# Router logits with the tokens stationary, two early subtractions in the norms, and one row load on another queue

## The edit

The router's product changes operands. Before, a tile of the router weights (8 columns) was loaded in TensorE and 512 tokens moved through, which gave the logits with experts on the partitions; they were copied to `lgT` and turned by four transposes. Now each 128 tokens of `H` are loaded and the 8 columns of weights move, 32 products instead of 8, and the logits come out with tokens on the partitions. All eight groups of transposes in `tokens` stand behind the products. In the norms the subtractions of tiles 0 and 1 are issued ahead of the wait for the spread deviation (`N_RSTD`). The load of the second slot's rows moves from SyncE's queue, where it stood with its wait for the scatter between granules 11 and 12, to ScalarE's queue, with the wait ahead of the first slot's `silu`.

```diff
@@ -369,7 +369,6 @@
         UTL = at("UTL", [P, PT, P], at_hl + 5632, F32R)
         small = at_hl + 11264
         rw = at("rw", [P, KT, EXPERTS], small)
-        lgT = at("lgT", [EXPERTS, S], small + 256)
         small = at_hh + 9728
         TE = ST * EXPERTS
         gt8 = at("gt8", [P, ST, EXPERTS, EXPERTS], small)
@@ -675,8 +674,6 @@
                 first = RAWS + 3
                 for g in range(first):
                     granule(g, owner[0])
-                sp.wait_ge(x_scattered, 16 * 2 * ST)
-                slot_rows(1)
                 stored = 0
                 for g in range(first, len(ORDER)):
                     s = ORDER[g][1]
@@ -806,7 +803,7 @@
 
             pool.wait_ge(x_zeroed, 16 * (SLOTS + 1))
             pool.wait_ge(ht_ready, 2 * ST)
-            pool.wait_ge(lg_ready, 6)
+            pool.wait_ge(lg_ready, 5)
             for t in range(ST):
                 for k in range(2):
                     pool.indirect_dma_start(x_rows[:, :], bass.IndirectOffsetOnAxis(ap=idx[:, k * ST + t:k * ST + t + 1], axis=0),
@@ -1243,7 +1240,9 @@
                 pe.wait_ge(rw_landed, 16)
                 for k in range(KT):
                     pe.wait_ge(h_ready, 2 * KT + k + 1)
-                    last = pe.matmul(bank[6][0:EXPERTS, :], rw[:, k, :], H[:, k, :], start=(k == 0), stop=(k == KT - 1))
+                    for t in range(ST):
+                        last = pe.matmul(bank[6][:, t * EXPERTS:(t + 1) * EXPERTS], H[:, k, t * P:(t + 1) * P], rw[:, k, :],
+                                         start=(k == 0 and t == 0), stop=(k == KT - 1 and t == ST - 1))
                 last.then_inc(lg_done, 1)
 
                 def tokens(q):
@@ -1254,21 +1253,14 @@
                         last = pe.transpose(bank[q % 6][:, k * P:(k + 1) * P], H[:, 4 * b + k, t * P:(t + 1) * P], ident)
                     last.then_inc(ht_done, 1)
 
-                for q in range(2):
+                for q in range(2 * ST):
                     tokens(q)
+
                 pe.wait_ge(lg_ready, 2)
-                for t in range(ST):
-                    last = pe.transpose(bank[7][:, t * EXPERTS:(t + 1) * EXPERTS], lgT[:, t * P:(t + 1) * P],
-                                        cst[0:EXPERTS, 0:EXPERTS])
-                last.then_inc(lg_done, 1)
-                for q in range(2, 2 * ST):
-                    tokens(q)
-
-                pe.wait_ge(lg_ready, 3)
                 ranks = bank[7][:, 64:64 + TE]
                 pe.matmul(ranks, cst[:, K_TRI:K_TRI + P], sel[:, :, :].rearrange("p t e -> p (t e)"),
                           start=True, stop=False)
-                pe.wait_ge(lg_ready, 4)
+                pe.wait_ge(lg_ready, 3)
                 pe.matmul(ranks, ones[:, :], before[:, 0:ST, :].rearrange("p t e -> p (t e)"), start=False, stop=True)
                 pe.matmul(bank[7][:, 64 + TE:64 + TE + EXPERTS], ones[:, :], before[:, ST, :], start=True, stop=True) \
                   .then_inc(lg_done, 1)
@@ -1357,7 +1349,7 @@
                         projection(g0 + k, g0 + k, s % 2, k, 3)
                         if k == 5:
                             pe.wait_ge(sg_ready, 3 * s + 3)
-                            pe.wait_ge(lg_ready, 7)
+                            pe.wait_ge(lg_ready, 6)
                             turn(0, lambda t: hot[:, t, :], ST)
                     pe.wait_ge(ys_ready, PRIMED + 2 * s)
                     pe.wait_ge(turn_head, q0 + 1)
@@ -1369,7 +1361,7 @@
                         down(g0 + KT + c, g0 + KT + c, c)
 
                 pe.wait_ge(ht_ready, 2 * ST)
-                pe.wait_ge(lg_ready, 5)
+                pe.wait_ge(lg_ready, 4)
                 for a_ in range(2):
                     for c in range(4):
                         k = 4 * a_ + c
@@ -1744,8 +1736,9 @@
                 act.activation(g12[:, 1, :], l12[:, 1, :], ACT.Exp).then_inc(gate_raised, 1)
                 for k in range(KT):
                     ahead(0, k + LEAD, D_PART)
+                act.wait_ge(x_scattered, 16 * 2 * ST)
+                act.dma_start(xs[1][:, :], x_rows[P:2 * P, :]).then_inc(xs_landed[1], 16)
                 silu(0, KT - 1)
-                act.wait_ge(x_scattered, 16 * 2 * ST)
                 for t in range(ST):
                     act.activation(H_tok[:, t, :], H_tok[:, t, :], ACT.Copy, scale=ALPHA).then_inc(h_scaled, 1)
                 with act.Fori(0, SLOTS // 2) as i:
@@ -2282,11 +2275,13 @@
                     dve.tensor_scalar(norm_diag[L][:, t * P:(t + 1) * P], ident, nst[:, 0, t:t + 1], None, ALU.mult) \
                        .then_inc(diag_ready, 1)
                 products(dve, L, N_SPREAD)
+                for k in range(2):
+                    step(dve.tensor_tensor(H[:, k, :], H[:, k, :], bank[4][:, :], ALU.subtract))
+                products(dve, L, N_RSTD)
                 for k in range(KT + 1):
                     if k < KT:
-                        step(dve.tensor_tensor(H[:, k, :], H[:, k, :], bank[4][:, :], ALU.subtract))
-                        if k == 0:
-                            products(dve, L, N_RSTD)
+                        if k >= 2:
+                            step(dve.tensor_tensor(H[:, k, :], H[:, k, :], bank[4][:, :], ALU.subtract))
                         dve.tensor_tensor(H[:, k, :], H[:, k, :], bank[3][:, :], ALU.mult).then_inc(y_ready, 1)
                     if split_ and k >= 1:
                         dve.wait_ge(h_ready, KT * (L - 1) + k)
@@ -2465,9 +2460,7 @@
                 dve.wait_ge(lg_done, 1)
                 dve.tensor_copy(iota[:, :], bank[7][:, 2 * P:3 * P]).then_inc(lg_ready, 1)
                 dve.wait_ge(lg_done, 2)
-                dve.tensor_copy(lgT[:, :], bank[6][0:EXPERTS, :]).then_inc(lg_ready, 1)
-                dve.wait_ge(lg_done, 3)
-                step(dve.tensor_copy(lg[:, :, :], bank[7][:, 0:TE].rearrange("p (t e) -> p t e", e=EXPERTS)))
+                step(dve.tensor_copy(lg[:, :, :], bank[6][:, 0:TE].rearrange("p (t e) -> p t e", e=EXPERTS)))
                 other = lg[:, :, :].unsqueeze(2).broadcast_to((P, ST, EXPERTS, EXPERTS))
                 own = lg[:, :, :].unsqueeze(3).broadcast_to((P, ST, EXPERTS, EXPERTS))
                 lower = cst[:, K_PAIR:K_TRI].rearrange("p (e j) -> p e j", j=EXPERTS)
@@ -2478,7 +2471,7 @@
                 step(dve.tensor_tensor(gt8[:, :, :, :], gt8[:, :, :, :], eq8[:, :, :, :], ALU.add))
                 step(dve.tensor_reduce(beat[:, :, :], gt8[:, :, :, :], AX.X, ALU.add))
                 dve.tensor_scalar(sel[:, :, :], beat[:, :, :], 2.0, None, ALU.is_lt).then_inc(lg_ready, 1)
-                dve.wait_ge(lg_ready, 3)
+                dve.wait_ge(lg_ready, 2)
                 for t in range(ST):
                     ins = dve.tensor_tensor(before[:, t + 1, :], before[:, t, :], sel[:, t, :], ALU.add)
                     if t < ST - 1:
@@ -2487,7 +2480,7 @@
                 for k in range(2):
                     lane.step(dve.tensor_scalar(sel12[:, k, :, :], beat[:, :, :], float(k), None, ALU.is_equal))
 
-                dve.wait_ge(lg_done, 4)
+                dve.wait_ge(lg_done, 3)
                 ranks = bank[7][:, 64:64 + TE].rearrange("p (t e) -> p t e", e=EXPERTS)
                 total = bank[7][:, 64 + TE:64 + TE + EXPERTS]
                 step(dve.tensor_copy(rank0[:, :], ranks[:, :, 0]))
```

## What the kernel has to compute

```python
def layer_norm(x, g, b):
    mu = jnp.mean(xf, -1, keepdims=True)
    var = jnp.mean(jnp.square(xf - mu), -1, keepdims=True)
    return ((xf - mu) * lax.rsqrt(var + LN_EPS) * g + b).astype(x.dtype)
...
def moe_swiglu(h, w_router, wg, wu, wd):        # h: 512 tokens x 1024, 8 experts, top 2
    logits = (h @ w_router).astype(jnp.float32)
    top_v, top_i = lax.top_k(logits, TOP_K)
    w_top = jax.nn.softmax(top_v, axis=-1)
    ...
    for e in range(N_EXPERTS):
        out = out + gate[..., e:e + 1].astype(h.dtype) * swiglu(h, wg[e], wu[e], wd[e])
...
        h = layer_norm(ALPHA * h + m, ln1_g[l], ln1_b[l])
        ...
        h = layer_norm(ALPHA * h + f, ln2_g[l], ln2_b[l])
```

## Where the time went without the edit

| | |
|---|---|
| time, median of 3 runs | 2355.13 us (2350.46 to 2360.42) |
| profiled execution: its own time, its span | 2353.95 us, 2352.1 us |
| TensorE busy | 2294.8 us (98%) |
| VectorE, ScalarE, GpSimd busy | 1459.4, 1185.2, 553.8 us (62, 50, 24%) |
| chain that ended last, by engine | PE 86%, DVE 6%, DMA 4%, ACT 2% |
| granted TensorE clock, 980 to 1016 us and 1200 to 1670 us | 0.81 and 1.00 |
| DMA moved, 1020 to 1040 us and 1040 to 1060 us | 314 and 416 GB/s |

### One profiled run, no edit

How to read it: one execution, slowest core, us unless ns; L and a number is a source line. 1 busy time by engine, 2 the same in 40 slices (tenths; PEclk the granted TensorE clock), 3 DMA queues, 4 the chain that set the end, 5 groups by cost and what they waited for, 6 DMA issues and landing times.

```text
span 2352.1 us, 30586 instructions
## 1 busy us (share of the span) xinstructions
PE 2294.8 (98%) x11059; PEld 1824.2 (78%) x11059; DVE 1459.4 (62%) x2159; ACT 1185.2 (50%) x1625; POOL 553.8 (24%) x230
## 2 busy tenths in 40 slices
PE   7999999999999999999999999999989999999998
PEld 5766777788888766688888888888866788788787
DVE  5277674621163576688889888898887572245333
ACT  4344342222233444377778777777764652334323
POOL 4212334544422221210000000000023344433342
PEclk9999999999999999999999999999998999999999
DMA  8211237823324211379999999999982233322232
GB/s 231 54 46 46 72 108 244 277 78 97 106 85 126 61 45 43 138 281 375 369 388 381 384 366 379 387 386 379 356 315 63 72 99 100 95 65 72 71 91 72
DMA packets 321096, 435.51 MB, mean 185 GB/s; under 512 B 15024, under 2 KB 259168, under 8 KB 320992
## 3 DMA queue, kind: packets, MB, share of 16 engines
q1 hardware_dynamic: 301356, 402.58, 49.1%
q10 hardware_dynamic: 17332, 23.17, 3.2%
q0 software_dynamic: 2304, 8.39, 0.9%
HBM read 409.97 MB, written 22.02 MB: 184 GB/s over the span
## 4 chain that ended last, share of the span: by engine, by line
PE 86%; DVE 6%; DMA 4%; ACT 2%; issue 1%; ACTq 0%; DVEq 0%; SPq 0%
PE bank L841 21%; PE bank L1284 18%; PE bank L845 10%; PE bank L1295 8%; PE bank L1463 6%; PE bank L1158 5%; DMA mod_raw<-in_w_mod_dram 2%; PE bank L1194 2%; PE bank L1133 2%; PE bank L1175 2%; DMA raw_m<-in_moe_wu_dram 1%; PE bank L1303 1%; DVE mod_sum L2255 1%; PE bank L1042 1%; PE bank L882 1%
## 5 line engine op out<-in xcount | busy, mean ns | idle before, releaser
L778 POOL TENSOR_TENSOR rest<-raw,head 128x1024 fp32r<-128x1024 f32 (+1 forms) x210 | 529.8, 2528 | 1025.3 <-ACT head L1593 997.2
L2543 DVE TENSOR_TENSOR rest_m<-raw_m,head_m 128x1408 fp32r<-128x1408 f32 (+1 forms) x405 | 576.4, 1458 | 86.0 <-ACT head_m L1663 81.3
L1663 ACT ACTIVATE head_m<-raw_m 128x1408 fp32r<-128x1408 f32 (+1 forms) x405 | 495.6, 1251 | 111.1 <-DMA raw_m<-in_moe_wu_dram 38.6
L1593 ACT ACTIVATE head<-raw 128x1024 fp32r<-128x1024 f32 (+1 forms) x210 | 225.7, 1077 | 247.8 <-PE bank L845 178.0
L841 PE MATMUL bank<-HH,head 128*128 128x512 f32 x760 | 307.0, 404 | 8.3 <-ACT head L1593 4.2
L841 PE MATMUL bank<-HL,head 128*128 128x512 f32 x760 | 301.2, 396 | 0.0
L1284 PE MATMUL bank<-head_m,XH 128*128 128x512 f32 x720 | 277.0, 385 | 0.7 <-DVE rest_m L2543 0.7
L1284 PE MATMUL bank<-head_m,XL 128*128 128x512 f32 x720 | 270.4, 375 | 0.0
L1284 PE MATMUL bank<-rest_m,XH 128*128 128x512 f32 x720 | 270.3, 375 | 0.0
L845 PE MATMUL bank<-HH,rest 128*128 128x512 f32 x760 | 192.7, 395 | 0.0
L841 PEld LDWEIGHTS bank<-HH,head 128*128 128x128 f32 x760 | 143.0, 188 | 49.0 <-issue 10.8
(11 more groups left out here) (459 smaller groups left out, 3845.6 us busy)
## 6 DMA issues: line engine op xcount, KB each, us to landing
raw_m<-in_moe_wg_dram SPq DMA_DIRECT2D x120, 704.0 KB, 8.0
raw_m<-in_moe_wu_dram SPq DMA_DIRECT2D x120, 704.0 KB, 7.0
raw_m<-in_moe_wd_dram SPq DMA_DIRECT2D x165, 512.0 KB, 5.2
raw<-in_w_in_dram SPq DMA_DIRECT2D x110, 512.0 KB, 4.0
raw<-in_w_o_dram SPq DMA_DIRECT2D x24, 512.0 KB, 4.0
mod_raw<-in_w_mod_dram ACTq DMA_DIRECT2D x12, 1024.0 KB, 6.6
raw<-in_ffn_wg_dram SPq DMA_DIRECT2D x22, 512.0 KB, 3.9
raw<-in_ffn_wu_dram SPq DMA_DIRECT2D x22, 512.0 KB, 3.9
```

The costliest lines, as they stand in the source:

```text
L778: pool.tensor_tensor(rest[slot][:, 0:kt, :], raw[slot][:, 0:kt, :], head[slot][:, 0:kt, :], ALU.subtract).then_inc(weights_split, 1)
L1593: act.activation(head[slot][:, 0:kt, :], raw[slot][:, 0:kt, :], ACT.Copy).then_inc(head_done, 1)
L1663: act.activation(head_m[at_ % HEADS_M][:, 0:w], raw_m[at_ % RAWS][:, 0:w], ACT.Copy) \
L2543: dve.tensor_tensor(rest_m[at_ % RAWS][:, 0:w], raw_m[at_ % RAWS][:, 0:w], head_m[at_ % HEADS_M][:, 0:w], ALU.subtract).then_inc(gran_spli ...
```

## On the chip

About level: a run takes 0.43% more time than it did.

The changed kernel takes 2364.45 us (median of 6 runs, 2361.19 to 2366.82) against 2355.56 us (6 runs, 2350.46 to 2360.42): the ratio is 1.0043, with a 95% interval of 1.0032 to 1.0054. It is slower, by 8.9 us in the medians and 10.1 us by the ratio.

What follows compares the result with a forecast made beforehand. TensorE, busy 98% of the span, was taken as the bound, so only microseconds where it waits could move. 1.2 and 0.1 us gained, 1 us lost, against 2355.13 us: predicted 2354.3 us, range 2349 to 2360.

Steps and rivals of the forecast that it cites:

- The row load, counted at 1 us lost: Second slot's rows: SyncE streams granule 12 on while the scatter drains, scatter ends about 1 us later, ScalarE waits: 1 us lost.
- The prediction's own sentence on the slower side: Scatter sharing transfer engines with granules 12 to 14 ends 4 us later, TensorE stands 8 us: 2363 us; slower's chance 0.06.
- The router, counted at 0.1 us gained: Router: 0.9 us gained without the lgT copy, against half of a 1 to 2 us later end: 0.1 us gained.
- the case that the clock rises: Router products: only if the clock stays low does the router end 1 to 2 us later; half of that was counted.
- the 3.8 us that was counted: Router: all 32 transposes ahead of the rank products make about 3.8 us, as 24 of them took 2.84 us.
- The norms, counted at 1.2 us gained: Early subtractions of 0.69 us fill VectorE's wait for the deviation: about 0.6 us in each of two norms, none in the first.

## Looking back

### Why the prediction was wrong

The measured outcome is 8.9 us slower (ratio 1.0043). The main cause is the new place of the second slot's row load. In its old place on SyncE's queue its wait for the scatter held back granule 12 and its followers (a granule is a piece of 704 KB of expert weights), and they came behind the load; in the new place these run beside the scatter and beside the load, and TensorE stood 8.1 us for the rows instead of 1.1. With the router undone and this move kept, the kernel was 1.0022 of before (1.0011 to 1.0032), 5.2 us, and TensorE stood 6.5 us. With nothing changed but that SyncE holds granule 12 until the scatter is done, or until the rows have landed, the whole change came back from 1.0043 (1.0032 to 1.0054) to 1.0015 and 1.0014, some 6.7 us. The second cause is the router: with the load put back and the router kept, 1.0015 (1.0007 to 1.0024), 3.5 us. Both of these keep the changed norms, which alone were worth nothing that can be measured: 1.0003 (0.9993 to 1.0012).

That the row load is the larger of the two rests on these ratios, and their intervals overlap; by the medians it is 3.7 us for the load and 3.2 us for the router. The traces do not settle it. At the last `down` product of the experts that uses `head_m`, counted from the last square of the third norm's residual, the whole change is 7.7 us behind the kernel before, 1.2 us with the router undone and 3.6 us with the load put back. But the kernel with the norms alone is 2.6 us ahead in the same count, and measured no difference, so a single trace is not good for 2 or 3 us.

The prediction forecast 2354.3 us and no measurable change, from 1.2 us gained in the norms, 0.1 us gained in the router and 1 us lost by the row load. (These terms make 2354.8; nothing hangs on the half microsecond.)

**The row load, counted at 1 us lost.** This is the step that failed most. It saw that granule 12 and its followers would run beside the scatter, and counted 1 us for the scatter's late end; it left out of the likeliest case that they run beside the load too. Measured alone it lost 5.2 us. The times from the end of the last scatter's issue to the load's issue, and from there to the first turn on TensorE, are:

| kernel | granules past 11 | scatter drains, us | load to turn, us | TensorE waits, us |
|---|---|---|---|---|
| before | behind the load, same queue | 8.4 | 3.9 | 1.07 |
| load put back on SyncE's queue, router changed | behind the load, same queue | 7.6 | 3.7 | 1.40 |
| the whole change | beside the scatter and the load | 10.7 | 7.4 | 8.14 |
| old router, load on ScalarE's queue | beside the scatter and the load | 10.7 | 7.4 | 6.53 |
| whole change, granules held until the scatter is done | beside the load | 7.7 | 6.2 | 3.92 |
| whole change, granules held until the rows have landed | none | 7.7 | 3.6 | 1.33 |

Two to three microseconds go in the drain and 3.5 us in the load, and the load takes 3.6 us from ScalarE's queue as well when nothing runs beside it. Granules issued 0.4 us behind it in its own queue, as before, did not slow it (3.7 and 3.9 us); the same granules issued at the same moment in the other queue did (6.2 us). The turn of the second slot's rows stands in TensorE's program behind granule 9, and the lateness past the work ahead of it is all idle time: 8.14 us.

The idle time has a second price, of which the prediction has no term. TensorE's granted clock was 0.50 at the end of the wait, and from the first turn of these rows to the second it then took 6.8 us in the whole change and 6.0 us with the router undone, against 4.3 us before.

The prediction's own sentence on the slower side had this mechanism: the rows at twice the 3.9 us seen before, TensorE standing 8 us, 2363 us. Measured were 7.4 us, 8.1 us and 2364.45 us. It was given a chance of 0.06, with a scatter that ends 4 us later. Counted from that last square, the scatter was over 5.9 us later: 3.6 us of it at the end of the last scatter's issue, from a router that had been counted as harmless, and 2.3 us in the drain. So that its 2363 us comes so near is in part luck: it has no loss by the router and none by the clock. The Trainium skill, page "DMA: Bandwidth & Descriptors", section "Queues, rings and completion order", says that SyncE and ScalarE each own a ring on every one of the same 16 transfer engines, and that an engine goes round between the rings that have work, packet by packet. The runs agree that a ring of its own does not keep a load apart: on ScalarE's queue it took 3.6 us alone, and 6.2 and 7.4 us with traffic in the other ring. That the turns go packet by packet no run here shows.

Not all of it stays. At the first turn of those rows the changed kernel is 9.4 us behind the kernel before, both counted from the last square of the third norm's residual (64.5 and 55.1 us), and at the second turn 11.9 us. At the last `down` product with `head_m` of the experts it is 7.7 us behind. Two waits of 0.75 us each that the kernel before has soon behind those turns, for `rest_m` ahead of granule 12 and for `U`, are gone; that they are gone because TensorE comes late, and where the rest is made up, is not shown.

**The router, counted at 0.1 us gained.** Measured 3.5 us lost; the terms were right in kind and too small in size. The prediction took 12 us for the 64 instructions (32 products) of the new form, priced by eight instructions of the norm's statistics that took 1.58 us, and then halved the loss for the case that the clock rises. Its price was too low: those eight did not run at the low clock throughout (the granted clock was 0.66 from 983 to 984 us and 0.50 only then), and after the change, at 0.50, the same eight took 1.85 us. The 64 took 13.8 us in the whole change, 0.215 us each, and the same in three of the other traces with the new products. The clock did not rise while they ran. TensorE alone, in stretches of 4 us (stretch, us, busy us, instructions, granted clock where 0.50 is 1.2 GHz and 1.00 is 2.4 GHz, DMA share, GB/s), with the whole change:

```profile
988.00:992.00 4.00, 4.00 (x14) 0.50 1.01 415
992.00:996.00 4.00, 2.64 (x13) 0.50 1.00 417
996.00:1000.00 4.00, 4.00 (x20) 0.50 1.03 427
1000.00:1004.00 4.00, 4.00 (x20) 0.50 0.48 196
1004.00:1008.00 4.00, 4.00 (x21) 0.50 0.00 0
1008.00:1012.00 4.00, 4.00 (x25) 0.62 0.00 0
1012.00:1016.00 4.00, 2.50 (x24) 1.00 0.00 0
```

and before, with the 512-column products from 990 to 1000 us:

```profile
988.00:992.00 4.00, 2.64 (x7) 0.50 1.02 422
992.00:996.00 4.00, 4.00 (x8) 0.80 1.02 418
996.00:1000.00 4.00, 3.11 (x7) 1.00 0.42 170
```

Before, the clock came back during the router's products, with idle time between them. After, TensorE is shown busy without a gap from 996 to 1008 us and stays at 0.50; the clock comes back only in the transposes that follow. In one trace, that of the kernel with the granules held until the scatter was done, the new products happened to begin at 1.00 (993 to 994 us), had 0.91 in the next microsecond, went on at 0.50, and took 12.0 us. The Trainium skill, page "TensorE: Matmul & The Clock Gate", section "What's actually happening", says that the gate follows how busy TensorE has recently been and that activity releases it. The traces bear that out for the 512-column products, but not for these, which the profile also counts as busy.

The transposes suffer with it: all 32 took 5.1 us, partly at 0.50, against the 3.8 us that was counted, and they stand ahead of the rank products. So the rank products start 27.5 us after the last square of the third norm's residual instead of 22.9, and the first scatter is issued after 33.3 us instead of 29.3. The first expert product is only 2.4 us late, since the gather then ran at the full clock and took 7.4 us instead of 9.0. With the load put back that scatter is late by the same 4 us, yet TensorE's wait for the rows was only 1.40 us, as the expert products ahead of the turn are themselves 2.4 us late.

**The norms, counted at 1.2 us gained.** Measured: nothing. The prediction took a wait that VectorE fills for a gain of the whole chain. That holds for the third norm, where VectorE does nothing but subtract and multiply: from its first subtraction to the end of its last product 11.7 us before, 11.0 us after, 0.7 us gained. In the second norm VectorE also makes `HL` from ScalarE's output: there the 0.8 us taken from the wait for the deviation came back as 0.7 us of wait for ScalarE, because the first product was no sooner. In the first norm there had been no wait to fill, and from the first subtraction to the last `HL` it went from 16.3 us to 17.3 us with the early subtractions. Some 0.6 us of that is the second subtraction, which now stands ahead of the first product. The other 0.4 us is a wait for the spread deviation, which TensorE made at a granted clock of 0.50 in this trace and at 1.00 in that of the kernel before; another trace with the edit, where it had the higher clock for longer, has 16.9 us. The gain and the losses are of one size, and the measured time shows no difference.

### What to carry to other kernels

A wait in a queue can be what keeps the transfers behind it out of the way of those that are on the critical path. Before moving it, list what will be in flight at that time and price the critical transfer at its duration beside that traffic, not at the one that the old trace shows. A long wait of TensorE also has to be priced with the work behind it at the low clock. Swapping the operands of a small product saves columns but turns the work into weight loads; price it at the low clock, since it may not bring the clock back, and count what stands behind it in the same engine's order.

### What the runs showed of the hardware

- One 512 KB load from DRAM took 3.6 us from issue to use on ScalarE's queue with no other load issued, and 3.7 to 3.9 us on SyncE's queue with 704 KB granules issued behind it in the same queue. On ScalarE's queue it took 6.2 us with granules issued on SyncE's queue at the same moment, and 7.4 us beside a stream of them.
- After 8.1 us without work TensorE went on at a granted clock of 0.50, and was back at 1.00 some 6 us later (1056 to 1058 us).
- Float32 products with 128 weight columns and 8 moving columns take 0.215 us an instruction at a granted clock of 0.50, and did not raise it in 12 us without a gap; in one trace the clock fell from 1.00 to 0.50 while they ran. Float32 products of 512 moving columns, with idle time between them, had it back at 1.00.
